# Re-laying the state-space blocks on the chip instead of through DRAM

### Which function is being tuned?

```python
proj = h @ w_in[l]
u = proj[..., ATTN_WIDTH + 2 * KV_WIDTH:]               # 1024 channels, 64 groups of 16
...
bu = einsum('lbgh,gph->lbgp', u, b_bar)                 # a group drives a 64-dim complex state
_, states = associative_scan(_ssm_combine, (a, bu), axis=0)
y = real(einsum('lbgp,ghp->lbgh', states, c_c)) + d * u
g = gelu(y)
out = g * sigmoid(g @ w_glu + b_glu)
```

### What does the change do?

Both DRAM round trips go. VectorE writes an input tile to `u` directly, in 16 operations of 32 partitions by 68 elements that also move between groups of 32 partitions. ScalarE copies an output block back from PSUM in 16 operations of the same size. The weights keep the channels in their own order, since each operation now moves one block of 32 channels. The three GELU steps sit in slots 13, 14 and 15 in place of 14, 15 and 16.

```diff
-    us = [place(f"us{i}", [P, STRIDE, NQ], where=region) for i in range(2)]
-    ys = [place(f"ys{i}", [P, MT], where=region) for i in range(2)]
+    region[0] = ssm_at + 4 * 4 * MT
...
-        GELU_SQ, GELU_TANH, GELU_HIGH = 14, 15, 16
+        GELU_SQ, GELU_TANH, GELU_HIGH = 13, 14, 15
...
             load_readout(0)
-            sp.wait_ge(u_landed[0], 16)
             load_trig(2)
             load_readout(1)
-            sp.wait_ge(u_landed[1], 16)
...
             def drive(i):
-                pe.wait_ge(u_landed[i % 2], 16 * (i // 2) + 16)
+                pe.wait_ge(evac_done, evacuated(T_B2 + i))
...
-            def feed(i):
-                act.wait_ge(evac_done, evacuated(T_B2 + i))
-                act.dma_start(urow[i].rearrange("s p q -> p s q"), us[i % 2][:]).then_inc(us_stored, 16)
-            def feed_back(i):
-                act.wait_ge(us_stored, 16 * i + 16)
-                act.dma_start(u[:, i, :], urow[i].rearrange("s (c j) q -> (s c) (j q)", j=PT)).then_inc(u_landed[i % 2], 16)
+            def quarter(c):
+                return slice(32 * c, 32 * c + 32)
             def y_out(i):
                 act.wait_ge(y_done, i + 1)
-                if i >= 2:
-                    act.wait_ge(ys_stored, 16 * i - 16)
-                act.activation(ys[i % 2][:], bank[2][:, 0:MT], ACT.Copy).then_inc(ys_ready, 1)
-                act.wait_ge(ys_ready, i + 1)
-                act.dma_start(yrow[i].rearrange("s (c j) q -> (s c) (j q)", j=PT), ys[i % 2][:]).then_inc(ys_stored, 16)
-            def y_back(i):
-                act.wait_ge(ys_stored, 16 * i + 16)
-                act.dma_start(u[:, i, :].rearrange("p (s q) -> p s q", s=STRIDE), yrow[i].rearrange("s p q -> p s q")).then_inc(y_landed, 16)
+                for e in range(STRIDE):
+                    for j in range(PT):
+                        last = act.activation(u[quarter(j), i, NQ * e:NQ * e + NQ], bank[2][quarter(e), NQ * j:NQ * j + NQ], ACT.Copy)
+                last.then_inc(ys_ready, 1)
...
             for s in range(SLOTS):
-                if 6 <= s < T2 + 6:
-                    y_back(s - 6)
                 if 5 <= s < T2 + 5:
                     y_out(s - 5)
-                if 1 <= s < T2 + 1:
-                    feed_back(s - 1)
...
                 split_after(T_B2 + s)
-                if s < T2:
-                    feed(s)
...
             def input_tile(i):
                 dve.wait_ge(tile_done, multiplied(T_B2 + i))
-                if i >= 2:
-                    dve.wait_ge(us_stored, 16 * i - 16)
-                dve.tensor_tensor(us[i % 2][:], bank[i % 2][:, 0:L2].rearrange("p (q s) -> p s q", s=STRIDE),
-                                  rstd[:].rearrange("p (q s) -> p s q", s=STRIDE), ALU.mult).then_inc(evac_done, 1)
+                one, root = (v.rearrange("p (q s) -> p s q", s=STRIDE) for v in (bank[i % 2][:, 0:L2], rstd[:]))
+                for j in range(PT):
+                    r = slice(32 * j, 32 * j + 32)
+                    for e in range(STRIDE):
+                        last = dve.tensor_tensor(u[32 * e:32 * e + 32, i, NQ * j:NQ * j + NQ], one[r, e, :], root[r, e, :], ALU.mult)
+                last.then_inc(evac_done, 1)
```

More of the change, by code:

```diff
@@ L125, in mixed_tile, with build @@
     return g + 8 if g < 8 else g - 8
-def build(nc, stream, params, tables, tables2, cbias, xrow, gfin, metaT, smat, out, stabs, urow, yrow):
+def build(nc, stream, params, tables, tables2, cbias, xrow, gfin, metaT, smat, out, stabs):
     at = [(nc.sbuf_base + 63) // 64 * 64]
@@ L419, in build @@
         trig_landed = [sem(f"trig_landed{i}") for i in range(3)]
-        us_stored = sem("us_stored")
-        u_landed = [sem(f"u_landed{i}") for i in range(2)]
         ys_ready = sem("ys_ready")
-        ys_stored = sem("ys_stored")
-        y_landed = sem("y_landed")
         meta_landed = sem("meta_landed")
@@ L1546, in gelu_square @@
             def gelu_square():
-                act.wait_ge(y_landed, 16 * T2)
+                act.wait_ge(ys_ready, T2)
                 for t in range(T2):
@@ L2148, in gelu_argument @@
                 dve.wait_ge(gelu_in, 1)
-                dve.wait_ge(y_landed, 16 * T2)
+                dve.wait_ge(ys_ready, T2)
                 for t in range(T2):
@@ L2676, in half_chunks @@
     return w.reshape(2, 8, P, NC, W).transpose(0, 3, 2, 1, 4).reshape(-1, P, CE)
[L2679 to L2683, removed]
 def ffn_chunks(up, down):
@@ L2708, in weight_stream @@
     q, k, v, u = np.split(w, [W2, W2 + KV2 * HD2, W2 + 2 * KV2 * HD2], 1)
-    parts += [chunks(by_channel(u, 1)), chunks(k), chunks(v), chunks(q)]
-    parts.append(by_channel(by_channel(a["w_glu_2"][0], 0), 1).reshape(T2, P, 2, 512).transpose(2, 1, 0, 3).reshape(2, P, CE))
-    w = np.concatenate([by_channel(a["w_out_2"][0][W2:], 0), a["w_out_2"][0][:W2]], 0)
+    parts += [chunks(u), chunks(k), chunks(v), chunks(q)]
+    parts.append(a["w_glu_2"][0].reshape(T2, P, 2, 512).transpose(2, 1, 0, 3).reshape(2, P, CE))
+    w = np.concatenate([a["w_out_2"][0][W2:], a["w_out_2"][0][:W2]], 0)
     parts.append(half_chunks(w))
@@ L2740, in small_params @@
     put("attn2_g", columns(a["attn_out_g_2"][0]))
-    put("ssm2_g", columns(by_channel(a["ssm_out_g_2"][0], 0)))
+    put("ssm2_g", columns(a["ssm_out_g_2"][0]))
     put("ssm_d4", np.tile(a["ssm_d_2"][0].reshape(PAIRS, 32).T, (STRIDE, 1)))
-    put("b_glu", columns(by_channel(a["b_glu_2"][0], 0)))
+    put("b_glu", columns(a["b_glu_2"][0]))
     put("lam_re", a["ssm_lambda_re_2"][0].reshape(PAIRS, P).T)
@@ L2824 @@
     args.append(nc.dram_tensor("out", (P, 2, D), F32, kind="ExternalOutput").ap())
-    for n, shape in (("stabs", (T2, P, TAB_ALL)), ("urow", (T2, STRIDE, P, NQ)), ("yrow", (T2, STRIDE, P, NQ))):
-        args.append(nc.dram_tensor(n, shape, F32, kind="Internal").ap())
+    args.append(nc.dram_tensor("stabs", (T2, P, TAB_ALL), F32, kind="Internal").ap())
     build(nc, *args)
```

### What does the profiler show before the change?

One profiled execution on the slowest core, in us unless ns is written; L12 is line 12 of the kernel. 1 busy time (PEld: TensorE's weight loads), 2 busy tenths in 40 slices (PEclk: granted clock), 3 DMA queues, 4 the chain that ended last, 5 costly groups with the idle time before them and its releaser, 6 DMA issues.

```text
span 3119.2 us, 45296 instructions
## 1 busy us (share of the span) xinstructions
PE 3099.6 (99%) x16368; PEld 2659.7 (85%) x16368; DVE 1839.2 (59%) x2369; ACT 1465.8 (47%) x2274; POOL 719.0 (23%) x746
## 2 busy tenths in 40 slices
PE   8999999999999999999999999999999999999999
PEld 7888888888888888888888888889888888888887
DVE  5676655555555567665555555567686555555554
ACT  5454544444345545454453444552565434444443
POOL 1422241231411143042314150115030101001010
PEclk9999999999999999999999999999999999999999
DMA  6534565655655554455556465657433555555554
GB/s 241 189 142 164 189 219 189 219 189 188 219 189 211 192 187 152 164 182 213 192 188 219 185 219 189 224 213 275 171 120 142 189 199 189 195 192 188 189 188 162
DMA packets 66640, 598.04 MB, mean 192 GB/s; under 512 B 14320, under 2 KB 24816, under 8 KB 31424
## 3 DMA queue, kind: packets, MB, share of 16 engines
q1 hardware_dynamic: 54912, 588.17, 51.7%
q10 hardware_dynamic: 11184, 5.49, 0.7%
q0 software_dynamic: 400, 2.44, 0.2%
HBM read 577.93 MB, written 18.15 MB: 191 GB/s over the span
## 4 chain that ended last, share of the span: by engine, by line
PE 95%; DVE 2%; DMA 1%; ACT 1%; issue 1%; ACTq 0%; DVEq 0%
PE bank L671 93%; DMA urow<-us 1%; PE bank L783 1%; DVE w_lo L1723 1%; PE bank L942 0%; ACT w_hi L1209 0%; PE bank L831 0%; DVE sb L2243 0%; DMA par<-params 0%; DMA u<-urow 0%; DVE w_lo L1717 0%; DVE gbuf L2208 0%; DVE ks L2186 0%; ACT act_hi L1559 0%; DVE act_lo L2216 0%
## 5 line engine op out<-in xcount | busy, mean ns | idle before, releaser
L671 PE MATMUL bank<-xg,w_hi 128*128 128x512 f32 (+1 forms) x4256 | 1434.4, 385 | 1.7 <-issue 1.7
L671 PE MATMUL bank<-xg,w_lo 128*128 128x256 f32 (+1 forms) x4064 | 1142.8, 281 | 0.0
L671 PEld LDWEIGHTS bank<-xg,w_hi 128*128 128x128 f32 x4256 | 789.6, 188 | 168.4 <-issue 2.3
L1717 DVE TENSOR_TENSOR w_lo<-raw,w_hi 128x1024 fp32r<-128x1024 f32 x512 | 668.1, 1341 | 439.4 <-ACT w_hi L1220 439.1
L1220 ACT ACTIVATE w_hi<-raw 128x1024 fp32r<-128x1024 f32 x512 | 514.0, 1052 | 634.4 <-PE bank L671 634.4
L671 PEld LDWEIGHTS bank<-xg,w_lo 128*128 128x128 f32 x4064 | 765.4, 188 | 0.9
L671 PE MATMUL bank<-w_hi,act_hi 128*128 128x512 f32 x1920 | 752.5, 392 | 0.2 <-issue 0.2
L671 PE MATMUL bank<-w_hi,act_lo 128*128 128x512 f32 x1920 | 747.7, 389 | 0.0
L671 PE MATMUL bank<-w_lo,act_hi 128*128 128x512 f32 x1920 | 747.2, 389 | 0.0
L1723 DVE TENSOR_TENSOR w_lo<-raw,w_hi 128x1024 fp32r<-128x1024 f32 x510 | 626.0, 1234 | 170.4 <-ACT w_hi L1209 169.4
L1209 ACT ACTIVATE w_hi<-raw 128x1024 fp32r<-128x1024 f32 x514 | 514.4, 1052 | 174.8 <-PE bank L671 147.6
(11 more groups left out here) (346 smaller groups left out, 2014.9 us busy)
## 6 DMA issues: line engine op xcount, KB each, us to landing
raw<-stream SPq DMA_DIRECT2D x260, 2048.0 KB, 7.7
stabs<-ssm_tabs SPq DMA_DIRECT2D x8, 1176.0 KB, 9.7
rdo<-stabs SPq DMA_DIRECT2D x8, 768.0 KB, 7.3
ssm_bc<-smat SPq DMA_DIRECT2D x8, 640.0 KB, 11.7
raw<-stream SPq DMA_DIRECT2D x4, 1024.0 KB, 8.6
stabs<-ssm_f SPq DMA_DIRECT2D x8, 512.0 KB, 10.8
drv<-stabs SPq DMA_DIRECT2D x8, 512.0 KB, 5.6
trig<-stabs SPq DMA_DIRECT2D x8, 408.0 KB, 5.9
```

Of the source, the lines that this page charges most:

```text
L671: return pe.matmul(o, a, b, start=start, stop=stop, skip_group_check=True)
L1717: dve.tensor_tensor(flat_lo[j][:, 1024 * h:1024 * h + 1024], flat_raw[r][:, 2048 * j + 1024 * h:2048 * j + 1024 * h + 1024], flat_hi[j][:, ...
```

### How fast was the old version?

| | before |
|---|---|
| time, median of 3 | 3119.67 us |
| profiled execution, time / span | 3120.97 / 3119.2 us |
| TensorE busy | 3099.6 us (99%) |
| weight loads busy | 2659.7 us (85%) |
| VectorE busy | 1839.2 us (59%) |
| ScalarE busy | 1465.8 us (47%) |
| GpSimd busy | 719.0 us (23%) |
| DMA traffic | 598.04 MB, mean 192 GB/s |
| queue q10 (11184 packets) | 5.49 MB, 0.7% of 16 engines |
| chain that ended last | PE 95%, DVE 2%, DMA 1%, ACT 1%, issue 1% |

### Did it help?

Run time stayed within half a per cent, up by 0.45%.

The changed kernel takes 3132.08 us (median of 6 runs, 3131.65 to 3132.47) against 3119.52 us for the kernel before (6 runs, 3111.37 to 3123.24): a ratio of 1.0045 (95% interval 1.0033 to 1.0056), 12.6 us slower. The profiled execution's span is 3130.2 us against 3119.2, 11.0 us more. Queue q10 moves 1.04 MB in 432 packets in place of 5.49 MB in 11184: the DRAM trips are gone.

A forecast was written before the change was run, and what follows sets the result against it. The prediction took TensorE, busy 99% of the span, to bound the kernel. It summed 8 us saved and 3.5 lost (1 for VectorE's input tiles, 2.5 for GELU) to 3115 us, range 3108 to 3123.

The forecast's parts named there:

- The 8 us saved: State-space slots, 2120 to 2160 us: removing ScalarE's wait for the stores of u recovers most of some 8 us.
- I estimate 0.2 us each, 3.3 us per tile: VectorE input tile: 16 operations on 68 elements, about 0.08 us fixed each, in place of one of 0.64 us.
- VectorE ... comes to about 9.6: just under TensorE's pace, so I charge 1 us: State-space slots: VectorE's busy time rises from 6.98 to about 9.6 per 10 us, costing 1 us over eight slots.
- I charge 2.5 us: GELU one slot earlier: its VectorE work beside both key normalisations delays two splits and the key shifts, costing 2.5 us.
- fit beside a tile's matmuls: Output blocks: ScalarE's 16 copies per block, about 4 us, fit beside a tile's matmuls.
- The named way to the slower side: Slots two to seven: 0.3 us operations make VectorE pace, stalls lower the clock, near 3128 us; slower given 0.18.

### Why was the prediction wrong?

**The main cause.** The change makes VectorE the pacemaker of the input slots. An input tile costs it 4.4 us in 16 small operations where it cost 0.64 us in one; from the fourth of the eight tiles on a slot takes VectorE 11.2 us, and TensorE, which needs 10.5, runs out of lead. With 8 operations of 64 partitions in their place (the same elements, each written to the partitions it was read from, so without the move between groups that the re-laying needs), the kernel took 3118.5 us in place of 3132.1. The move of the GELU is the second cause: taken back alone it gave 3124.9 us. Both edits together gave 3111.9 us, so they add up to 20 us, against a saving of 6 to 8.

**The 8 us saved: right in the main, but most of it is clock.** The prediction read a hole of about 70 missing matmuls out of the stretches from 2110 to 2150 of the kernel before and gave it to ScalarE's wait for the stores to DRAM. The first of these stretches holds 81 (length, then TensorE's busy us and its instructions):

```profile
2110.00:2120.00 10.00, 9.71 (x81) 9.52 (x80) 9.90 (x15) 2.01 (x2) 7.18 (x6) 1.00 0.99 394
```

That hole is closed in the kernel after (86 matmuls from 2120). With both new costs cut, the kernel ends at 3111.9 us, 6.1 us below the kernel before measured beside it (3118.0) and 7.6 below the 3119.5 beside the changed kernel. With the input sent through DRAM again and the outputs kept on the chip, the hole returns behind a wait of 15.27 us, and the time is that of the kernel before, 3118.7 us. What the prediction did not separate: only 2.8 of the 8 us are idle time (0.29, 1.15 and 1.36 us), and some 5 are the granted clock of 0.65 and 0.84 from 2130 to 2150, which does not fall in every execution. Of 52 executions of the kernel before beside the experiments, the seven with a mean granted clock of 1.000 took 3110.6 to 3114.8 us, much as the kernel with both costs cut (3111.6 to 3113.8).

**"I estimate 0.2 us each, 3.3 us per tile": wrong, and worth 5.4 us of the miss.** A small operation came every 0.274 us, 4.4 us per tile. The estimate took the fixed share from the products, of which each starts before the one ahead has ended (0.44 us long, 0.36 apart). The 16 write another group of 32 partitions every time, and then the next starts 0.01 us after the end of the one before. With the same 16 kept on one group for four in a row, they came 0.18 us apart, the tile took 3.3 us, and the kernel 3126.7 us in place of 3132.1. The Trainium skill has this on its page "VectorE: DVE Perf Modes", section "Two Vector instructions with no wait between them": an instruction whose output, or an input, starts in another group of 32 partitions than the last one in the same memory did is held until all earlier Vector instructions have finished. The trace agrees: 0.01 us between end and start at each change, an overlap of 0.08 us where the group stays.

**"VectorE ... comes to about 9.6: just under TensorE's pace, so I charge 1 us": wrong, and the step that decided.** With half the operations 13.6 us came back, so the input tiles cost at least that, not 1 us. A busy share of 9.6 in 10 was already next to the limit, and the profile shows 9.69 to 9.74 in every stretch from 2110 to 2170 us. What counts is the slot, 11.2 us on VectorE against 10.5 on TensorE; halving the operations brought VectorE's slot to 10.0 us, and TensorE kept its pace there, with VectorE just as busy. VectorE was the limit. A tile of the forecast size would not have saved the charge: with the tile at 3.3 us (16 operations, four in a row on one group) the kernel still took 3126.7 us, 8.1 more than with 8 operations, and VectorE's slot was still 11.07 us, since the weight split behind the tile then took 3.48 us in place of 2.50. The second hole, 7.1 us, is this debt coming due. It shows as a wait for a readout table in the DMA queue, behind a weight load that VectorE's late split releases; but with the table issued first the time did not move (3131.9 us), and TensorE's readouts came 11.2 us apart, behind VectorE's scans and GpSimd's work on them instead.

**What the sum left out: the first tile.** Two PSUM banks take turns. The first bank is free again when the last of the 16 operations is done, not after 0.64 us, so TensorE waits 3.8 us before the third tile, with a granted clock of 0.84 behind it: 5.4 us in all. With 8 operations the wait was 1.6 us, and the clock stayed at 1.00. What fell away here and in the second hole, 3.8 and 7.1 us, makes up most of the 13.6.

**GELU, "I charge 2.5 us": the crowding right, the path and the size off.** The prediction saw the GELU's VectorE work beside both key normalisations and charged delayed splits and key shifts. The longest wait was another: the second GELU step stood behind the second key normalisation, the third step on ScalarE behind it, and behind that the copy of a value block that TensorE needed (3.8 us). The term measured 6.7 us in the stretches and 7.2 us in the run with the old slots. Idle time rose from 2.0 to 5.4 us, and the granted clock, 1.00 there before, fell to 0.67, which the forecast left at full speed.

**ScalarE's output copies, "fit beside a tile's matmuls": right.** Sixteen take 3.67 us, and the outputs alone on the chip cost nothing (ratio 0.9999, 0.9989 to 1.0009).

**The named way to the slower side was the true one.** The prediction put it at 0.3 us per operation, VectorE about 1.5 us late in each of six slots, a lowered clock, 3128 us, outside its own range. It came at 0.274 us and 0.7 us late per slot; the first tile's wait, which that sum did not have, and the GELU's larger loss brought it to 3132 us, so that the time came near is in part luck. What failed is the weight it was given: 0.27 us was well within the doubt of an estimate that no row had shown for so small an operation.

### What carries over to other kernels?

When work moves off a DMA onto an engine, add up that engine's whole slot, in time from start to start, and compare it with the slot of the engine that must not wait; a margin of a few per cent is none. What moves earlier in that slot can meet another engine's work and get longer. Price an operation from one of its own shape: many small operations that hop between groups of partitions do not overlap as large ones on all partitions do. And where a buffer is freed by the last of several operations, all of them stand in its turnaround.

### What did the runs show of the hardware that was not expected?

- The move between groups of 32 partitions lengthens no operation: 263 ns (median) with it and 258 without, at 32 partitions, and 268 ns at 64. The Trainium skill says as much in "Vector Engine (DVE) Microarchitecture Reference", section 3.8 (The reshape front-end and per-opcode configuration): moves of up to 32 partitions between groups are free. The trace agrees for one operation alone; a run of them pays by the lost overlap, 4.4 against 3.3 us for 16.
- A faster VectorE tile can slow its neighbour: when the tile ended 1.1 us earlier in its slot, the weight split behind it ran beside GpSimd's operations and took 3.48 in place of 2.50 us, and the last of these operations 1.75 in place of 0.77. With half the operations it was 2.95, and 1.26 in place of 0.74 for the operation behind the split. That the two engines hold each other up is read from the overlap, not tested alone.
- What a wait costs varies with the granted clock behind it: 0.84 behind the wait of 3.8 us for the first input tile and 0.66 behind that of 3.3 us for the readout table, but 1.00 in the stretches behind the hole of 2.4 us from 2120 to 2130 with the inputs through DRAM, where the kernel before shows 0.65 and 0.84 behind 1.15 and 1.36 us. The times of the kernel before spread over 12 us, those of the kernel after over 0.8. They follow its mean granted clock: beside the experiments seven executions at 1.000 took 3110.6 to 3114.8 us, five at 0.997 took 3121.5 to 3122.2; that the clock behind this one hole makes the spread fits this and was not tested.
